# Transposes of rotated keys, rotated queries and gate columns, placed later in TensorE's list

**Trace summary.** The page is one execution under the profiler, slowest core; times in us unless marked ns, Lnnn a source line. Parts: engine busy times, 40 slices in busy tenths (PEclk is TensorE's granted clock), DMA queues, the critical chain, the costliest instruction groups (busy, mean ns, idle before and its releaser), DMA issues.

```text
span 1752.3 us, 21948 instructions
## 1 busy us (share of the span) xinstructions
PE 1661.3 (95%) x8074; PEld 1373.7 (78%) x8074; DVE 868.2 (50%) x1222; ACT 652.1 (37%) x1019; POOL 807.0 (46%) x666
## 2 busy tenths in 40 slices
PE   2898999999999999999999999989879999999997
PEld 1676878787878888888888889778758888888886
DVE  5546554555385445643335434586575754113324
ACT  3444434343323322542124323355225543334431
POOL 1274555546445545454454454232334555444444
PEclk8899999999999999999999999999989999999999
DMA  8120222112225445244545542221102143232221
GB/s 333 45 76 29 93 73 74 72 72 97 73 72 212 167 147 198 99 163 167 180 163 189 192 156 87 74 73 49 49 24 72 51 166 106 85 111 97 90 99 64
DMA packets 36392, 194.40 MB, mean 111 GB/s; under 512 B 4032, under 2 KB 6336, under 8 KB 20928
## 3 DMA queue, kind: packets, MB, share of 16 engines
q1 hardware_dynamic: 24768, 151.06, 24.0%
q10 hardware_dynamic: 11520, 41.95, 7.0%
HBM read 190.90 MB, written 2.10 MB: 110 GB/s over the span
## 4 chain that ended last, share of the span: by engine, by line
PE 83%; DVE 10%; ACT 2%; issue 2%; DMA 1%; POOL 0%; SPq 0%; DVEq 0%; ACTq 0%; POOLq 0%
PE main L857 63%; PE main L853 8%; PE main L850 2%; PE auxB L1010 1%; PE auxD L1089 1%; PE main L916 1%; DVE tmp L2390 1%; DMA ada_first<-w_ada 1%; PE auxD L1154 1%; DVE tmp L1840 1%; DVE ysum L2096 1%; PE auxC L1082 1%; PE auxB L1076 1%; DVE ada_first L2008 1%; ACT w_hi L1303 0%
## 5 line engine op out<-in xcount | busy, mean ns | idle before, releaser
L666 POOL TENSOR_TENSOR w_lo<-raw,w_hi 128x512 fp32r<-128x512 f32 (+1 forms) x522 | 693.6, 1361 | 747.4 <-ACT w_hi L1303 743.6
L857 PE MATMUL main<-h_hi,w_hi 128*128 128x512 f32 (+1 forms) x1088 | 429.9, 395 | 5.5 <-ACT h_hi L1482 4.8
L857 PE MATMUL main<-h_lo,w_hi 128*128 128x512 f32 (+1 forms) x1088 | 425.8, 391 | 0.0
L857 PE MATMUL main<-h_hi,w_lo 128*128 128x512 f32 (+1 forms) x1088 | 425.8, 391 | 0.0
L1303 ACT ACTIVATE w_hi<-raw 128x1024 fp32r<-128x1024 f32 (+2 forms) x268 | 258.1, 1011 | 243.7 <-PE main L857 180.0
L857 PEld LDWEIGHTS main<-h_hi,w_hi 128*128 128x128 f32 (+1 forms) x1088 | 204.4, 188 | 53.4 <-issue 7.2
L857 PEld LDWEIGHTS main<-h_hi,w_lo 128*128 128x128 f32 (+1 forms) x1088 | 204.2, 188 | 45.5 <-issue 0.8
L857 PEld LDWEIGHTS main<-h_lo,w_hi 128*128 128x128 f32 (+1 forms) x1088 | 204.3, 188 | 42.2 <-issue 0.2
L1983 DVE SCALAR_TENSOR_TENSOR tmp<-main,par,tmp 128x511 f32<-128x511 f32 x88 | 65.9, 749 | 165.5 <-ACT tmp L1415 164.0
L2008 DVE SCALAR_TENSOR_TENSOR ada_acc<-ada_raw,cs,ada_acc 128x1024 f32<-128x1024 f32 x70 | 106.7, 1524 | 35.1 <-DMA ada_raw<-w_ada 26.1
L1840 DVE SCALAR_TENSOR_TENSOR tmp<-main,half,tmp 128x511 f32<-128x511 f32 (+2 forms) x96 | 71.8, 748 | 44.2 <-ACT tmp L1324 41.8
(11 more groups left out here) (468 smaller groups left out, 2717.6 us busy)
## 6 DMA issues: line engine op xcount, KB each, us to landing
raw<-stream SPq DMA_DIRECT2D x118, 1024.0 KB, 4.8
ada_raw<-w_ada ACTq DMA_DIRECT2D x80, 512.0 KB, 4.6
ada_first<-w_ada SPq DMA_DIRECT2D x16, 512.0 KB, 6.9
raw<-stream SPq DMA_DIRECT2D x8, 768.0 KB, 4.2
raw<-stream SPq DMA_DIRECT2D x8, 640.0 KB, 3.9
x<-x_in SPq DMA_DIRECT2D x2, 2048.0 KB, 9.8
out<-x SPq DMA_DIRECT2D x16, 128.0 KB, 1.8
con<-consts SPq DMA_DIRECT2D x1, 486.0 KB, 4.0
```

Source lines behind the costliest of these rows:

```text
L666: nc.gpsimd.tensor_tensor(w_lo[:, s, a:b], raw[:, s, a:b], w_hi[:, s, a:b], ALU.subtract).then_inc(lo_done, 1)
L857: ins = nc.tensor.matmul(bank[0:n, :], w[:, k, col:col + n], a[:, ka_, :], start=start, stop=stop)
```

**Starting point.**

| | before |
|---|---|
| median of 3 runs | 1754.83 us (1752.57 to 1756.19) |
| the profiled execution, its own time | 1754.44 us |
| its span | 1752.3 us |
| TensorE busy | 1661.3 us (95%), 8074 matmuls |
| VectorE busy | 868.2 us (50%) |
| ScalarE busy | 652.1 us (37%) |
| GpSimd busy | 807.0 us (46%) |
| mean granted TensorE clock | 0.978 |

**Task.**

```python
def token_mixer(h, w_in, ...):
    proj = h @ w_in
    qk_ml, v_ml, o_ml, gates, q_at, kv_at = jnp.split(proj, cuts, axis=-1)
    qk_ml = jax.nn.silu(causal_dwconv(qk_ml, ml_conv_w, ml_conv_b))
    ...
    h_ml = mlstm_chunkwise(q_ml, k_ml, v_ml, i_pre, logf)
    ...
    q_at = rope(q_at.reshape(B, S, ATT_H, ATT_HD), pos)
    k_at = rope(kv_at[..., :ATT_KV * ATT_HD].reshape(B, S, ATT_KV, ATT_HD), pos)
    o_at = sliding_window_attention(q_at, k_at, v_at, attn_sinks)
    return jnp.concatenate([h_ml, o_at], axis=-1) @ w_out
```

**Patch.** The steps are the same; five entries of `plan_steps` change places. `rope_k` goes from the middle of QA0 to the middle of QA1. `rope_q` 0 and 1 go from the end of GA to the middle of QK0. `rope_q` 2 and 3 go from the end of QK0 to the middle of QK1. `ml_columns` goes from the middle of QK1 to its end. Since the lists drive every engine, ScalarE's copies and VectorE's copies of these steps move with them.

```diff
-    mid[at["QA0"][0]] += [("rope_k", 0)]
-    end[at["GA"][0]] += [("rope_q", 0), ("rope_q", 1), ("ml_gates", 0)]
-    mid[at["QK"][0]] += [("ml_scan", 0)]
-    end[at["QK"][0]] += [("rope_q", 2), ("rope_q", 3), ("ml_exp", 0)]
-    mid[at["QK"][1]] += [("ml_columns", 0)]
+    mid[at["QA1"][0]] += [("rope_k", 0)]
+    end[at["GA"][0]] += [("ml_gates", 0)]
+    mid[at["QK"][0]] += [("rope_q", 0), ("rope_q", 1), ("ml_scan", 0)]
+    end[at["QK"][0]] += [("ml_exp", 0)]
+    mid[at["QK"][1]] += [("rope_q", 2), ("rope_q", 3)]
+    end[at["QK"][1]] += [("ml_columns", 0)]
```

**Outcome.** The kernel needs nearly the same time, 0.25% more.

The changed kernel takes 1757.73 us (median of 11 runs, 1755.5 to 1761.68), the kernel before beside it 1754.25 us (11 runs, 1750.58 to 1756.19). The ratio is 1.0025 with a 95% interval of 1.0017 to 1.0033: slower by 3.0 to 5.8 us, beyond 0.2% by its middle. The size was put too low: +2.9 us, against 3.5 by the medians and 4.4 by the ratio. The profiled execution took 1757.73 us, with a span of 1755.9 where that of before was 1752.3.

What follows compares the result with a forecast made beforehand. TensorE was taken as the bound, held up by ScalarE's late release of PSUM bank A. Terms -1.03 - 0.73 - 3.86 + 7.30 + 1.2 gave +2.9 us, with clock price unchanged: 1757.7 us, range 1752.5 to 1760.5 us.

Steps and rivals of the forecast that it cites:

- Keys: TensorE's wait before the rotated keys' transposes goes and all after QA1 moves ahead; gain 1.03 us.
- Blocks 0 and 1: In the middle of QK0, the 0.73 us wait goes and a 7.30 us wait for ScalarE comes before block 1.
- Blocks 2 and 3: In the middle of QK1, the 3.86 us wait goes and a 1.2 us wait comes before block 3.
- The clock terms of before and after then cancel, or give at best 1.2 us.: Half clock after the new 7.30 us wait costs the same 2.66 us as after the old 3.86 us wait.
- 1757.7 us: Forecast time of the changed kernel: +2.9 us against the median of the runs, 1754.83 us.
- I see nothing later that takes the 2.9 us back.: After the moved steps, units start from one another's ends on TensorE, so the whole 2.9 us stays.
- Gate columns: Moved half a unit later, their 1.51 us of TensorE work costs the same and no wait appears.
- the slow rival: VectorE becomes late in the attention through the gate columns' copies: some 1759.7 us; chance 0.22.
- The faster rival, rotation not slowed: VectorE's tile 3 combinations run fast, gates start 4.4 us earlier: 1753.3 us, or 1750.6 with clock kept up; chance 0.07.
- The waits just go: Both query block pairs wait only 0.73 us for an idle ScalarE and the clock stays up: 1748.0 us; chance 0.03.
- absorbed: VectorE sets the pace in the attention, so TensorE's 2.9 us of lateness vanishes there: 1754.8 us; chance 0.11.

Runs made afterwards that it cites:

- e1: The kernel before with only the keys' step moved, to the middle of QA1; ratio 0.9995 (0.9986 to 1.0004) to the kernel before.
- e2: The kernel before with only query blocks 0 and 1 moved, to the middle of QK0; ratio 1.0023 (1.0013 to 1.0034).
- e6: The changed kernel with the sine product of the query rotation written to PSUM bank C instead of SBUF; 1.0002 of the kernel before.
- e9: The changed kernel with VectorE's signal for ScalarE's gate functions given ahead of its three memsets; 1.0002 of the kernel before.
- e13: The changed kernel with TensorE kept busy in its two waits by 31 and 6 small matmuls; 1.0020 (1.0011 to 1.0029) of the kernel before.
- e4: The kernel before with only the gate columns moved, to the end of QK1; ratio 1.0004 (0.9995 to 1.0013).
- e14: The kernel before, nothing moved, with query blocks alternately in PSUM banks A and D; ratio 1.0024 (1.0014 to 1.0034).
- e5: The changed kernel with query blocks alternately in PSUM banks A and D; 0.9993 (0.9984 to 1.0002) of the kernel before, median 1752.59 us.
- e10: The kernel before with keys and gate columns moved, query blocks in two banks, sine product in PSUM, early gate signal; median 1750.11 us, ratio 0.9972.
- e12: The changed kernel's places for all steps, plus two banks for query blocks, sine product in PSUM, early gate signal; 1750.21 us, 0.9980 of before.
- e3: The kernel before with only query blocks 2 and 3 moved, to the middle of QK1; ratio 1.0061 (1.0049 to 1.0074).

**Why the prediction was right and where it was wrong.**

- *Keys.* Right. The wait is gone and the start of all that follows QA1 moved by 1.1 us (gates at 1132.16 instead of 1133.30 us). Alone it is too small for the timing to prove (e1).
- *Blocks 0 and 1: a wait of 7.30 us, as ScalarE's list decides.* Right: 7.34 us, restart at 1139.90 where 1140.03 was worked out. e2 shows it alone, e6 and e9 show that it follows the start of the gates one for one.
- *Blocks 2 and 3: 1.2 us.* The end was right (1155.50 for 1155.85 us), the wait is 1.73 us, since TensorE came 0.9 us sooner than I said (block 2 at 1153.17 for 1154.10 us).
- *"The clock terms of before and after then cancel, or give at best 1.2 us."* This is the step that failed. After the first wait the half clock ended earlier than before: from 1139.90 to 1153.17 us TensorE needs 13.27 us where full clock needs 0.41 + 11.01, so 1.85 us lost, not 2.66. That was within the bound, but e13 shows that it does not matter, as the second wait takes up the difference. Nothing was priced for the clock after the second wait, and there it fell: 7.19 instead of 5.68 us for the part, 1.51 us. I had taken only a wait of 3.86 us as one that lets the clock fall. Both sizes are of one execution; after the first wait e6 lost 2.65 us and e9 2.38 in the same place. With what was measured the sum is -5.62 + 7.34 + 1.73 - 0.81 + 1.51 = +4.15 us, against 4.09 in the third scores.
- *1757.7 us.* That this was met to 0.03 us is partly luck: the kernel before measured 1754.25 us and not the 1754.83 that I started from, and the difference was as much larger than summed.
- *"I see nothing later that takes the 2.9 us back."* Nearly so: 0.6 of 4.1 us is gone by the end of the recurrence. There the kernel before has a stretch at half clock (0.50 in the slice at 1267 us) that the changed one has not (1.00 in the slice at 1271 us). Most of what that spares comes back at the next wait, at L1196: 1.84 us where the kernel before waits 0.84 (L1195). Why the clock stayed up there was not tried.
- *Gate columns.* Right (e4): no new wait between 1160 and 1200 us, so the slow rival did not come about. The slowing has another cause than the one that I gave for a time above 0.2%.
- *The faster rival, rotation not slowed.* Its condition did not arise (the last combination still takes 1.38 us at 1126.42 us). Its price was wrong as well: I gave 4.4 us, and e6, which brings the condition about, measured 1.25, because GA itself is complete only then.
- *"The waits just go"* and *absorbed*: neither; ScalarE's order and the lag at the third scores rule them out.

**What to carry to other kernels.**

A step that moves in one list moves in every engine's list: price the wait at its new place by what stands ahead of its partner on the engine that releases the bank, and work out the clock time of that, not the age of the data. Moves that wait for one chain don't add up. In the kernel before a second bank only moved the wait down the list (e14 was slower for it), while it helped the changed one (e5). With the chain shortened and two banks the place hardly mattered (e10, e12). And after each wait that is added, price the work behind it at half clock as well, even when the wait is short.

**What was not expected of the hardware.**

- The granted clock fell to half at 1157.6 us behind a wait of 1.73 us and small matmuls; it did not in e6 and e9, behind 1.22 us. Yet the last wait's length alone does not decide: behind the wait before the third scores, 0.90 to 0.95 us in every run, it fell in e3, e5, e10 and e12 and in none of the others. What decides, no run here shows.
- The fall that cost most had small work and then a full part behind it: in e3, half clock until 1167.4 us, third scores 9.5 us late.
- A matmul of 128 x 128 in fp32 takes 0.223 us start to start and shows as two records in the trace; a transpose of the same shape and type took 0.10 us (four in 0.41 us).
- With one of its two inputs in PSUM, VectorE's combination of 128 x 128 took 0.28 us beside GpSimd, with both in SBUF 1.38 us, and writing the product to PSUM cost it nothing (0.69 us for 128 x 512, as to SBUF).
